# Latent attention's stage in another order: pooling columns first, scores of four heads together, convolution and splits elsewhere

**Profile.** How to read it: one execution, slowest core, us unless ns; L and a number is a source line. 1 busy time by engine, 2 the same in 40 slices (tenths; PEclk the granted TensorE clock), 3 DMA queues, 4 the chain that set the end, 5 groups by cost and what they waited for, 6 DMA issues and landing times.

```text
span 818.9 us, 12438 instructions
## 1 busy us (share of the span) xinstructions
PE 747.8 (91%) x5004; PEld 601.7 (73%) x5004; DVE 403.6 (49%) x703; ACT 279.4 (34%) x480; POOL 46.1 (6%) x88
## 2 busy tenths in 40 slices
PE   4998889999898989999899888999998989899992
PEld 4987777789787966555499678878897888655551
DVE  4774975664537512111558388548444582121125
ACT  4455343435424111111334552434544231111111
POOL 3400000000004100000010000001000000000000
PEclk8999999999999999999999999999999998999996
DMA  8981224584329259999974231356641651799971
GB/s 279 349 280 52 79 69 160 186 275 140 122 65 398 57 206 364 417 415 415 323 259 141 104 104 52 103 195 216 207 158 49 253 210 51 269 396 415 416 302 54
DMA packets 62529, 176.13 MB, mean 215 GB/s; under 512 B 3856, under 2 KB 37056, under 8 KB 53248
## 3 DMA queue, kind: packets, MB, share of 16 engines
q1 hardware_dynamic: 57856, 162.80, 54.2%
q0 software_dynamic: 4032, 12.24, 4.5%
q10 hardware_dynamic: 576, 0.20, 0.1%
HBM read 174.18 MB, written 1.05 MB: 214 GB/s over the span
## 4 chain that ended last, share of the span: by engine, by line
PE 71%; DVE 15%; DVEq 4%; issue 4%; ACT 4%; DMA 1%; POOL 0%; ACTq 0%; POOLq 0%; SPq 0%
PE ring L1818 14%; PE ring L1851 7%; PE quad L1452 5%; PE quad L1454 5%; PE quad L1453 5%; PE ring L1452 5%; PE ring L1454 5%; PE ring L1453 5%; PE quad L1863 4%; DVE w_lo L889 3%; PE ring L1725 2%; PE ring L1704 2%; PE quad L1768 1%; DVE x_lo L914 1%; PE quad L1769 1%
## 5 line engine op out<-in xcount | busy, mean ns | idle before, releaser
L889 DVE TENSOR_TENSOR w_lo<-raw,w_hi 128x1024 fp32r<-128x1024 f32 (+1 forms) x116 | 132.8, 1185 | 90.6 <-ACT w_hi L619 88.0
L1452 PE MATMUL ring<-x_hi,w_hi 128*128 128x256 f32 x480 | 141.8, 295 | 15.2 <-DVE x_lo L914 5.2
L619 ACT CAST w_hi<-raw 128x1024 fp32r<-128x1024 f32 (+1 forms) x116 | 112.2, 1018 | 81.7 <-PE quad L1454 73.7
L1453 PE MATMUL ring<-x_lo,w_hi 128*128 128x256 f32 x480 | 138.5, 289 | 0.0
L1454 PE MATMUL ring<-x_hi,w_lo 128*128 128x256 f32 x480 | 138.4, 288 | 0.0
L1452 PEld LDWEIGHTS ring<-x_hi,w_hi 128*128 128x128 f32 x480 | 95.0, 198 | 20.1 <-issue 10.6
L1453 PEld LDWEIGHTS ring<-x_lo,w_hi 128*128 128x128 f32 x480 | 95.2, 198 | 0.5 <-issue 0.5
L1454 PEld LDWEIGHTS ring<-x_hi,w_lo 128*128 128x128 f32 x480 | 94.9, 198 | 0.0
L637 ACT ACTIVATE arena<-ring 128x512 f32<-128x512 f32 (+1 forms) x68 | 36.6, 567 | 78.0 <-PE ring L1454 64.2
L1818 PE MATMUL ring<-raw,x_slots 128*64 128x256 f32 x448 | 56.6, 410 | 4.4 <-ACT arena L837 4.4
L1379 DVE TENSOR_TENSOR y_lo<-ring,y_hi 128x512 fp32r<-128x512 f32 x32 | 22.1, 692 | 72.9 <-ACT y_hi L844 72.9
(11 more groups left out here) (294 smaller groups left out, 1306.8 us busy)
## 6 DMA issues: line engine op xcount, KB each, us to landing
raw<-in_moe_w_gate SPq DMA_DIRECT2D x20, 1024.0 KB, 5.9
raw<-in_moe_w_up SPq DMA_DIRECT2D x16, 1024.0 KB, 8.5
w_raw<-in_moe_w_up SPq DMA_DIRECT2D x16, 1024.0 KB, 10.7
w_raw<-in_moe_w_down SPq DMA_DIRECT2D x16, 1024.0 KB, 10.2
raw<-in_w_in SPq DMA_DIRECT2D x14, 1024.0 KB, 11.3
raw<-in_moe_w_down SPq DMA_DIRECT2D x12, 1024.0 KB, 9.6
raw<-in_xattn_wk SPq DMA_DIRECT2D x8, 1024.0 KB, 6.0
raw<-in_w_out SPq DMA_DIRECT2D x8, 1024.0 KB, 5.0
```

The source lines that it names most:

```text
L619: nc.scalar.copy(unit_slot(u, 0, n)[:, s], raw[:, SLOT[u], s]).then_inc(hi_done, 1)
L889: low = nc.vector.tensor_tensor(unit_slot(u, 1, n)[:, s], raw[:, SLOT[u], s], unit_slot(u, 0, n)[:, s].bitcast(F32), ALU.subtract)
L1452: mm(out, a_hi, b_hi, start=first, stop=False)
L1453: mm(out, a_hi, b_lo, start=False, stop=False)
```

**Timings so far.**

| what | value |
|---|---|
| time, median of 3 (lowest, highest) | 823.14 us (821.7, 824.42) |
| the profiled execution's own time, its span | 820.59 us, 818.9 us |
| busy share of TensorE, VectorE, ScalarE | 91%, 49%, 34% |
| chain that ended last: TensorE, VectorE, ScalarE | 71%, 15%, 4% |
| mean granted TensorE clock | 0.967 |
| all waits of TensorE from 65 to 130 us (layer 1's attention stage) | 8.5 us |
| TensorE busy in 65 to 95, in 95 to 122 us | 23.59 of 30, 24.77 of 27 us |

**Computes.**

```python
z = x @ w_in
za, zb, zc, zd = jnp.split(z, [P_A, P_A + P_B, P_A + P_B + P_C], axis=-1)
ya = chunked_spatial_gating(za, ...)       # gelu, rms_norm of v, causal mixing of 128-row chunks, u * mixed
# latent attention, 8 heads, causal, 64 + 32 (rotary) score columns
c_q, c_kv = rms_norm(zb[..., :256]), rms_norm(zb[..., 256:384])
q, kv = c_q @ w_uq, c_kv @ w_ukv
s = (q_nope @ k_nope + q_rope @ k_rope) * scale
p = softmax(where(causal, s, -inf)); yb = p @ v
# short gated convolution
b_gate, c_gate, h = jnp.split(zc, 3, axis=-1)
yc = b_gate * conv3(c_gate * h, conv_w)
# pooling: trailing means over 2, 4, 8, 16 rows, less the row itself, then a 64x64 product a group
yd = (einsum(window_mean(zd) - zd, pool_w)) * pool_scale
y = jnp.concatenate([ya, yb, yc, yd], axis=-1) @ w_out
x = layer_norm(ALPHA * x + y)
# then: cross-attention into mem (its keys: mem @ wk), and the mixture of experts; two such layers
```

**Change tried.** The last three projected units change from c, h, d to d, c, h, and their ring jobs move. Pooling is computed on VectorE right after the d columns are there, ahead of the first score. The transposes `wst` and the projection of c stand ahead of the scores, and scores 0 to 3 follow one another behind them, with all four maxima in a row. Splits of unit 8 are made in halves between the heads (`hi_half`, `lo_half`). The memory's transposes stand ahead of the first probabilities' transposes, xk0 ahead of attend(0). The convolution's arithmetic moves behind the maxima of heads 6 and 7, the gating's last product and split behind the norms of heads 6 and 7; the numbers that the output units wait for in `y_ready` follow.

```diff
@@ -47,7 +47,7 @@
 
 
 
-IN_UNITS = ["cq", "ckv", "v", "u", "b", "c", "h", "d"]
+IN_UNITS = ["cq", "ckv", "v", "u", "b", "d", "c", "h"]
 U_K = len(IN_UNITS)
 K_EARLY = 3
 U_OUT = U_K + K_EARLY
@@ -82,12 +82,11 @@
     jobs += [("cq", "act"), ("ckv", "dve"), ("v", "act"), ("ssq", "dve"), ("ssk", "dve"), ("u", "act"),
              ("rb0", "dve"), ("b", "act")]
     jobs += [(f"q{i}", "act") for i in range(4)]
-    jobs += [("kn0", "act"), ("kn1", "act"), ("vv0", "act"), ("vv1", "act"), ("c", "act")]
+    jobs += [("kn0", "act"), ("kn1", "act"), ("vv0", "act"), ("vv1", "act"), ("d", "act")]
     jobs += [(f"qt{i}", "act") for i in range(4)]
-    jobs += [("s0", "act"), ("s1", "act"), ("s2", "act"), ("s3", "act"), ("wst", "act"), ("h", "act"),
-             ("pt0", "act"), ("pt1", "act"), ("s4", "act"), ("s5", "act"), ("d", "act")]
+    jobs += [("wst", "act"), ("c", "act"), ("s0", "act"), ("s1", "act"), ("s2", "act"), ("s3", "act"), ("h", "act")]
     jobs += [(f"mt{i}", "dve") for i in range(4)]
-    jobs += [("pv0", "dve"), ("xk0", "act"), ("mix", "dve"), ("pt2", "act"), ("pt3", "act"), ("s6", "act"),
+    jobs += [("pt0", "act"), ("pt1", "act"), ("s4", "act"), ("s5", "act"), ("xk0", "act"), ("pv0", "dve"), ("mix", "dve"), ("pt2", "act"), ("pt3", "act"), ("s6", "act"),
              ("s7", "act"), ("xk1", "act"), ("pv1", "dve"), ("pt4", "act"), ("pt5", "act"), ("xk2", "act"),
              ("yd", "dve"), ("pv2", "dve"), ("pt6", "act"), ("pt7", "act"), ("pv3", "dve"), ("xk3", "act")]
     jobs += [(f"xb{i}", "dve") for i in range(4)]
@@ -610,13 +609,18 @@
                 elif l:
                     act.wait_ge(unit_used, used(max(USERS[RAW_SLOTS + 2 * u + i][-1] for i in range(2)), l - 1))
 
+            def hi_half(u, l, n, a):
+
+                if a == 0:
+                    act.wait_ge(raw_full[SLOT[u]], landed(u, l))
+                    slot_free(u, l)
+                s = slice(a * n // 2, (a + 1) * n // 2)
+                nc.scalar.copy(unit_slot(u, 0, n)[:, s], raw[:, SLOT[u], s]).then_inc(hi_done, 1)
+
             def hi(u, l, n):
 
-                act.wait_ge(raw_full[SLOT[u]], landed(u, l))
-                slot_free(u, l)
                 for a in range(2):
-                    s = slice(a * n // 2, (a + 1) * n // 2)
-                    nc.scalar.copy(unit_slot(u, 0, n)[:, s], raw[:, SLOT[u], s]).then_inc(hi_done, 1)
+                    hi_half(u, l, n, a)
 
             def hi_rotary(l):
 
@@ -720,26 +724,27 @@
                                          ACT.Copy).then_inc(act_emptied, 1)
                 for i in range(2):
                     move(f"vv{i}", l, vv[:, i, :], bank(f"vv{i}"))
-                move("c", l, zc, bank2("c"), unit=5)
-                ahead(5)
+                move("d", l, pa[:, :, PAD:], bank2("d"), unit=5)
                 for i in range(4):
                     t, h = i % 2, 4 * (i // 2)
                     move(f"qt{i}", l, qh[:, h:h + 4, t * P:(t + 1) * P],
                          bank(f"qt{i}").rearrange("p (h n) -> p h n", h=4))
+                move("wst", l, wsT[:].rearrange("p a b -> p (a b)"), bank("wst"))
+                ahead(5)
+                move("c", l, zc, bank2("c"), unit=6)
+                hi_half(U_K, l, NORMAL, 0)
                 exps(0, l)
                 exps(1, l)
+                hi_half(U_K, l, NORMAL, 1)
                 exps(2, l)
                 exps(3, l)
-                move("wst", l, wsT[:].rearrange("p a b -> p (a b)"), bank("wst"))
-                move("h", l, chp[:, :, CONV_W - 1:], bank2("h"), unit=6)
-                ahead(6)
+                move("h", l, chp[:, :, CONV_W - 1:], bank2("h"), unit=7)
+                x_high("mt", l)
                 probs_t(0, l)
                 probs_t(1, l)
+                ahead(7)
                 exps(4, l)
                 exps(5, l)
-                move("d", l, pa[:, :, PAD:], bank2("d"), unit=7)
-                x_high("mt", l)
-                ahead(7)
 
                 def keys(i):
                     move(f"xk{i}", l, kT[:, 2 * i:2 * i + 2, :], bank2(f"xk{i}"), unit=K_UNITS[i])
@@ -1151,25 +1156,61 @@
 
                 nc.vector.memset(pb_[:, :, 0:1], 0.0)
                 nc.vector.memset(pc[:, :, 0:2], 0.0)
-                head_max(0, l)
-                head_max(1, l)
+                dve.drain()
+                dve.wait_ge(const_full, 48)
+
+                dve.wait_ge(act_emptied, emptied("d", l))
+                W = PAD + SEQ
+                nc.vector.tensor_tensor(pb_[:, :, 1:], pa[:, :, 1:], pa[:, :, 0:W - 1], ALU.add)
+                dve.drain()
+                nc.vector.tensor_tensor(pc[:, :, 2:], pb_[:, :, 2:], pb_[:, :, 0:W - 2], ALU.add)
+                dve.drain()
+                nc.vector.tensor_tensor(pb_[:, 1, 4:], pc[:, 1, 4:], pc[:, 1, 0:W - 4], ALU.add)
+                dve.drain()
+                nc.vector.tensor_tensor(pc[64:, 1, 8:], pb_[64:, 1, 8:], pb_[64:, 1, 0:W - 8], ALU.add)
+                dve.drain()
+                halves = ((slice(0, 64), 0, pb_), (slice(64, P), 0, pc), (slice(0, 64), 1, pb_), (slice(64, P), 1, pc))
+                for rows, c, s in halves:
+
+                    nc.vector.tensor_tensor(s[rows, c, PAD:2 * PAD], s[rows, c, PAD:2 * PAD], pinv[rows, c, 1:], ALU.mult)
+                dve.drain()
+                for rows, c, s in halves:
+                    nc.vector.scalar_tensor_tensor(gt[rows, c, :], s[rows, c, PAD:], pinv[rows, c, 0:1],
+                                                   pa[rows, c, PAD:], ALU.mult, ALU.subtract)
+                dve.drain().then_inc(pooled, 1)
+
                 ahead(5)
-                head_max(2, l)
-                head_max(3, l)
+                for h in range(4):
+                    head_max(h, l)
+                lo_half(U_K, l, NORMAL, 0)
                 head_norm(0, l)
                 head_norm(1, l)
+                lo_half(U_K, l, NORMAL, 1)
+                head_norm(2, l)
+                head_norm(3, l)
+                x_low("mt", l, 1)
+                head_max(4, l)
+                head_max(5, l)
+                ahead(7)
+                head_norm(4, l)
+                head_norm(5, l)
+                split_pair(0)
+
+                dve.wait_ge(misc_ready, misc_done("mix", l))
+                bs2 = bass.AP(bs[:].tensor, 0, [list(bs[:].ap[0]), [CHUNK, 2], [0, T], [1, CHUNK]])
+                g4 = vz.rearrange("p a (t n) -> p a t n", t=T)
+                nc.vector.tensor_tensor(g4, bank2("mix").rearrange("p a (t n) -> p a t n", t=T), bs2, ALU.add)
+                dve.drain().then_inc(dve_emptied, 1)
+                head_max(6, l)
+                head_max(7, l)
+                ahead(8)
 
                 dve.wait_ge(act_emptied, emptied("h", l))
                 nc.vector.tensor_tensor(chp[:, :, CONV_W - 1:], chp[:, :, CONV_W - 1:], zc, ALU.mult)
                 dve.drain()
-                ahead(6)
                 for c in range(2):
                     nc.vector.tensor_scalar(zc[:, c, :], chp[:, c, 0:SEQ], cw[:, c, 0:1], None, ALU.mult)
                 dve.drain()
-                head_norm(2, l)
-                head_norm(3, l)
-                head_max(4, l)
-                head_max(5, l)
                 for k in range(1, CONV_W):
                     for c in range(2):
                         nc.vector.scalar_tensor_tensor(zc[:, c, :], chp[:, c, k:k + SEQ], cw[:, c, k:k + 1], zc[:, c, :],
@@ -1178,48 +1219,13 @@
                 nc.vector.tensor_tensor(zc, zc, zb, ALU.mult)
                 dve.drain()
                 split_y(6, 2, zc)
-                x_low("mt", l, 1)
-                ahead(7)
-                split_pair(0)
-                dve.wait_ge(const_full, 48)
-
-                dve.wait_ge(act_emptied, emptied("d", l))
-                W = PAD + SEQ
-                nc.vector.tensor_tensor(pb_[:, :, 1:], pa[:, :, 1:], pa[:, :, 0:W - 1], ALU.add)
-                dve.drain()
-                nc.vector.tensor_tensor(pc[:, :, 2:], pb_[:, :, 2:], pb_[:, :, 0:W - 2], ALU.add)
-                dve.drain()
-                nc.vector.tensor_tensor(pb_[:, 1, 4:], pc[:, 1, 4:], pc[:, 1, 0:W - 4], ALU.add)
-                dve.drain()
-                nc.vector.tensor_tensor(pc[64:, 1, 8:], pb_[64:, 1, 8:], pb_[64:, 1, 0:W - 8], ALU.add)
-                dve.drain()
-                halves = ((slice(0, 64), 0, pb_), (slice(64, P), 0, pc), (slice(0, 64), 1, pb_), (slice(64, P), 1, pc))
-                for rows, c, s in halves:
-
-                    nc.vector.tensor_tensor(s[rows, c, PAD:2 * PAD], s[rows, c, PAD:2 * PAD], pinv[rows, c, 1:], ALU.mult)
-                dve.drain()
-                for rows, c, s in halves:
-                    nc.vector.scalar_tensor_tensor(gt[rows, c, :], s[rows, c, PAD:], pinv[rows, c, 0:1],
-                                                   pa[rows, c, PAD:], ALU.mult, ALU.subtract)
-                dve.drain().then_inc(pooled, 1)
-
-                dve.wait_ge(misc_ready, misc_done("mix", l))
```

(101 more changed lines are left out.)

**Estimate beforehand.** It took TensorE to bound the stage: 8.5 minus 1.8, some 6.7 us a layer, 13.4 us in two, less 1.4 us for late output units, gave 12 us. Forecast 811 us, range 806.5 to 817.5.

**Outcome.** Change in run time: -2.6%.

The changed kernel takes 802.52 us, median of 4 runs (797.88 to 803.56), the kernel before 822.47 us beside it: 20.0 us less, ratio 0.9739 with the 95% interval 0.9702 to 0.9777. The profiled execution took 797.88 us with a span of 796.1 us, 22.8 us under the span before. TensorE, VectorE and ScalarE are busy for 93%, 51% and 35% of it; the chain that ended last holds TensorE with 79% and VectorE with 10%.

What follows compares the result with a forecast made beforehand.

Steps and rivals of the forecast that it cites:

- where the change acts, TensorE is the limit: In the latent attention's stage TensorE bounds the time: 91% busy over the run, 71% of the chain of waits.
- the waits that go, 8.5 us a layer, and the ones that come, 1.8 us: TensorE's stage waits: 8.5 us minus about 0.8 at h's projection and 1 for x_low, some 6.7 us a layer.
- Pooling fitted as forecast: Pooling, 5.5 us, fits VectorE's idle 11.43 us before the first score bank; d is emptied near 66 us.
- TensorE's work is the same afterwards, so only its gaps can be won: In the attention's stage TensorE's work stays unchanged; only its waits, 8.5 us in layer 1, can be saved.
- 1.4 us taken off for output units that come late: At the output units, VectorE's late conv, mix and weight splits were expected just in time; 1.4 us deducted for misses.
- slower if the late work queues on VectorE, so that the output units wait: Late conv, heads 6 and 7, mix, splits queue; output units wait over 6 us a layer more: about 825 us; slower 0.04.

Runs made afterwards that it cites:

- the first fills: Kernel before with idle identity products in TensorE's gaps of the stage (14, 7, 18, 7 and 5 calls): 824.99 us, ratio 1.0008.

**Why the prediction was wrong: the limit was VectorE, and the gain 20 us instead of 12.**

**The main cause of the measured outcome.** The kernel became 20.0 us faster (822.47 to 802.52 us, ratio 0.9739, 0.9702 to 0.9777) because VectorE, which was the limit of the attention's stage from about 80 to 113 us (29.29 of 33 us busy, and the chain of waits runs through it), was relieved there: 5.5 us of pooling went into its own idle stretch ahead of the scores, the convolution went behind the maxima of heads 6 and 7, under TensorE's projections, and the first scores came behind the projection of c, when pooling was done. The stage, from the first product of the three moved projections to the first of the output projection, went from 62.70 to 53.01 us in layer 1 and from 64.14 to 54.58 us in layer 2.

Two runs show that VectorE was the limit in the old kernel. With the convolution moved alone, nothing was won (ratio 0.9993, 0.9965 to 1.0021): TensorE's wait ahead of attend(0), the first product of probabilities and values, fell from 2.3 to 0.2 us, and 1.7 us appeared ahead of pooling's product and 1.4 at the last scores. With idle products (of the identity, with a result that nobody reads) in TensorE's gaps, which kept its clock at 1.00, layer 1's stage took 62.70 us as before. In the changed kernel three parts were put back, one at a time: pooling put back late cost 10.2 us (812.7 us), the convolution put back early 12.5 us (814.99 us, one execution), the scores put back ahead of the projection of c 7.5 us (810.04 us, one execution). Together these are 30 us and more than the whole gain, so the parts do not add up one by one, and each of these kernels is still 8 to 13 us faster than the old one beside it (823.13 us). Pooling and the scores were not moved alone in the old kernel, and the smaller parts of the change (the places of the memory's transposes and of their first key projection xk0, the splits in halves, the gating's last product) were not tried by themselves; what each would give is not shown.

**Step: where the change acts, TensorE is the limit.** Wrong for the middle of the stage. It was read from the whole run (91% busy, 71% of the chain), and the list of waits names who was waited for, not how full that engine was. The sum of the waits still came out nearly right, because the change relieves VectorE enough to make TensorE the limit again.

**Step: the waits that go, 8.5 us a layer, and the ones that come, 1.8 us.** Right. Measured were 2.1 us: 1.7 where 1 was expected ahead of the probabilities' transposes, behind VectorE's low part of the memory's transposes, and 0.4 where 0.8 was expected ahead of the projection of h. Of the listed waits 6.4 us a layer went, 6.7 were forecast. Pooling fitted as forecast: it began at 66.31 us, and the first maximum came at 74.20 us.

**Step: TensorE's work is the same afterwards, so only its gaps can be won.** This is the term that failed: TensorE's own products were put down as no gain. Layer 1's stage lost 9.7 us, 6.5 of it idle time of TensorE (8.6 to 2.1) and 3.2 busy time (54.06 to 50.89) for the same 416 instructions; in layer 2 it was 6.8 and 2.8 us. About half of the 3.2 us can be named from the timelines: attend(0) and xk0 took 1.55 and 6.66 us before, the granted clock being 0.57 from 93 to 97 us, behind the 2.3 us gap, and 0.70 and 6.03 us after, 1.5 us less. The memory's transposes took 2.40 us before and 1.95 after. The rest was not taken apart. A measure of what TensorE could win once VectorE no longer held it up: with idle products put into five of the old kernel's gaps, at a clock of 1.00, layer 1's stage kept its 62.70 us, of which 6.9 were idle products and 3.9 waits. That is 10.8 us that TensorE's own work did not need, where the list of waits had 8.5.

**The clock's share.** By itself it is small in the old kernel. Its two stages had three falls of the clock: 0.57 from 93 to 97 us in layer 1, 0.83 from 490 to 500 and from 510 to 520 us in layer 2. With the idle products all three were gone, so the gaps brought them; but layer 1's stage stayed at 62.70 us and only layer 2's fell, by 1.45 us, since the fall in layer 1 lay where VectorE was the limit and the one at 510 to 520 us of layer 2 did not. In the changed kernel, where TensorE is the limit, a fall costs time: layer 2's stage has one behind the same 1.7 us wait that brought none in layer 1, and is 1.57 us longer (54.58 against 53.01 us). TensorE in the ten us around that wait in layer 2:

```profile
474.00:484.00 10.00, 8.23 (x50) 0.83 0.35 109
```

The Trainium skill, TensorE: Matmul & The Clock Gate, section Terms, puts the penalty of time at the low level at that time times (1 - K/N), K/N being one half there. For the 4 us from 93 to 97 us at a mean of 0.57 this makes an estimate of 4 x 0.43 = 1.7 us, and for each fall of 0.83 over 10 us in layer 2 one of 1.7 us as well. In the old kernel the runs differ: 0 us measured in layer 1, and 1.45 us for the two falls of layer 2. In the changed kernel's layer 2 the 1.57 us agree. With the scores put back ahead of the projection of c there was a 4 us gap and 0.72 from 70 to 82 us; by the page's rule an estimate of 3.4 us, measured 1.7 us more on the projections of c and h behind it and 0.5 us on the transposes between, a part of the low time (0.84 from 70 to 74 us) lying in the gap itself.

**Step: 1.4 us taken off for output units that come late.** None came late: their first product waited for nothing; the split it needs ended one us before it. The deduction was a guess and went the wrong way; without it the sum would have been 13.4 us, still short of 20.0. The row of VectorE's work behind the maxima could have been added up: 5.4 us of convolution, 0.9 of a pair's split and 2.4 of the weight's, from 102.4 to 111.3 us.

**Step: slower if the late work queues on VectorE, so that the output units wait.** It has the right mechanism, and the run with pooling put back late shows it at work in layer 1, with waits of 0.9, 0.9 and 0.4 us at the transposes of heads 4 and 5, at xk2 (the third key projection) and at the first output unit. In the change it is kept off by pooling having gone ahead, with 1 us to spare.

The profiled execution makes the gain look larger (22.8 us of span). Its stages account for 19.3 us; the rest is falls of the clock in other places that vary from one execution to the next (mean granted clock 0.969 to 0.980 over the runs of the changed kernel).

The Trainium skill, Perfetto Trace Analysis, section Optimization Strategies, advises, for a matmul engine that waits on others, to work on the engine that blocks the critical path. This case agrees: what was worked on is VectorE's order, and TensorE's busy time from 80 to 113 us rose from 28.07 to 31.23 us.

**What to carry to other kernels.**

Take the busy share and the chain for the stretch, not for the run: an engine with a 49% share can be the limit for 33 us at a time, and have 11 us idle right ahead of them. If it is, hiding one of TensorE's waits may only move it, as it did here; look for work whose input exists already in the idle stretch, and place what is needed last under the next long projection. When such a stage is relieved, the gain can be more than the listed waits, here 9.7 us for 6.4 listed.

**What the runs showed of the hardware.**

- A gap of 2.3 us on TensorE was followed by a granted clock of 0.57 over the next 4 us (the 1.2 GHz level for most of it), and with a wait of 7.5 us, to 93.5 us, it was 0.66 from 88 to 98 us. Nearly equal gaps did not always do the same: the waits at heads 4 and 5 (1.0 and 0.7 us) went with a fall in layer 2 (0.83 from 510 to 520 us) and with none in layer 1, and so did the changed kernel's 1.7 us wait (0.83 from 474 to 484 us, and 1.00 from 80 to 113 us).
- Products of the identity, put into such gaps with a result that nobody reads, kept the clock at 1.00 through both stages.
- A product call of the identity in fp32 (128x128, moving 128) shows as two matmuls of 0.12 us each, one behind the other, 0.24 us a call: 28 matmuls in 3.3 us. That is what made the first fills twice as long as planned.
- A fall of the clock was free where VectorE was the limit (62.70 us with it and 62.70 us without) and cost 1.57 us where TensorE was (54.58 against 53.01 us in the changed kernel's two layers).
